# Hybrid decoder layer on eight cores: the prompt's heads as pairs of 64x64 matrices in place of block-diagonal 128x128 ones, with doubled buffers and a new written order

## The edit

**Operands.** The block-diagonal tiles go, with `pool_by_head`, `pool_P_bd` and `pool_P_U`. PE reads `Xs`, `KHk`, `KHb`, `rp`, `vv`, `Hp`, `Ub` and `Vst` directly, and each product of a head pair becomes two of 64x64, head 0 on the array's upper left quarter and head 1 on its lower right one (`by_head`). The centred copy `Vc` goes; `Y` uses the first 64 columns of `Vst`. Results become half as wide: `NT` and `N` share one bank and one DVE operation, `N2` and `NT2` one bank and one ACT copy, `Ktk` and `Ktb` likewise (`Kt`); `TT`, `TTf` and `AkT` have 256 elements instead of 512. In branch B one POOL copy `Cb` of 260 elements stands for `Cbd` and `nbd`.

**Buffers.** `NN`, `TT`, `AkT`, `Wb` and `Ub` exist once more, by the parity of the chunk, and the waits on them reach back two chunks.

**Order.** `SECTION` is written anew. Stages per section stay the same but for `bd` (gone) and `A`, which has five parts in place of four.

```diff
+def by_head(pe, out, lhsT, rhs, start=True, stop=True):
+
+    for e in range(2):
+        i = mm(pe, out(sl_(e)), lhsT(sl_(e)), rhs(sl_(e)), start=start, stop=stop)
+    return i
...
 def pe_P_L(k, g, l):
-    pe, m, QA, QV, cur = k.nc.tensor, k.m, k.QA, k.QV, k.NN[(l - 1) % 2]
+    pe, m, QA, QV, cur = k.nc.tensor, k.m, k.QA, k.QV, k.NN[g % 2][(l - 1) % 2]
...
-    if l < 5:
-        pb = v4(QA.fill(pe, "NT2", g, l))
-        for hp in range(4):
-            i = mm(pe, pb[:, hp, :], cur[:, 1, hp, :], cur[:, 0, hp, :])
-        i.then_inc(QA.full, 1)
-    pb = v4(QA.fill(pe, "N2", g, l))
+    pb = QA.fill(pe, "N2", g, l).rearrange("p (a h t) -> p a h t", a=2, h=4)
     for hp in range(4):
-        i = mm(pe, pb[:, hp, :], cur[:, 0, hp, :], cur[:, 1, hp, :])
+        if l < 5:
+            by_head(pe, lambda r: pb[r, 0, hp, :], lambda r: cur[r, 1, hp, :], lambda r: cur[r, 0, hp, :])
+        i = by_head(pe, lambda r: pb[r, 1, hp, :], lambda r: cur[r, 0, hp, :], lambda r: cur[r, 1, hp, :])
     i.then_inc(QA.full, 1)
...
 def pe_P_mn(k, s, m_):
...
-        mm(pe, pb[:, hp, :], k.Cbd[:, hp, :], k.qs[:, hp, :], start=True, stop=False)
+        by_head(pe, lambda r: pb[r, hp, :], lambda r: k.Cb[r, hp, 0:64], lambda r: k.qs[r, hp, :], start=True, stop=False)
...
 def act_P_L(k, g, l):
...
-    elif g:
-        act.wait_ge(*QV.filled("TT", g - 1, 6))
-    if l < 5:
-        pb = QA.take(act)
-        act_f(act, nxt[:, 0, :, :], v4(pb), AF.Copy).then_inc(*A.frees(QA))
+    elif g > 1:
+        act.wait_ge(*QV.filled("TT", g - 2, 6))
+    h = slice(0, 512) if l < 5 else slice(256, 512)
     pb = QA.take(act)
-    act_f(act, nxt[:, 1, :, :], v4(pb), AF.Copy).then_inc(*A.frees(QA))
+    act_f(act, nxt[:].rearrange("p a h t -> p (a h t)")[:, h], pb[:, h], AF.Copy).then_inc(*A.frees(QA))
...
 def dve_P_H(k, g):
...
-    if g > 1:
-        v.wait_ge(*m.at("Hbd", g - 2))
+    if g:
+        v.wait_ge(*k.QA.filled("Y", g - 1))
...
-def pool_P_bd(k, g_):
...
-    for src, dst in ((k.Xs, k.Xbd[p]), (k.KHb, k.Kbbd), (k.KHk, k.Kkbd), (k.vv, k.Vbd)):
-        i = pool_by_head(k, dst, src[s % 2][:, :, 64 * c:64 * c + 64])
-    i.then_inc(*G.put("bd", g_))
...
 SECTION = """
-L:-1:4 norm:1 qk:0:1 md:-1:1 og:0:0 T:-1:5 ii:0 mf:-1:1 W:-1 L:-1:5 bd:0 v:0 head:1:1 head:1:0 mn:-1:1 T:-1:6 A:0:0 head:1:2 A:0:1
...
+norm:1 za:-1:1 md:-1:1 U:-2 T:-1:5 mf:-1:1 qk:0:1 og:0:0 A:0:0 L:-1:5 ii:0 mn:-1:1 H:-2 A:-1:1 A:-1:3 T:-1:6 L:0:1 mb:-1:1
...
```

More of the change, by code:

```diff
@@ L323, in memory_prompt @@
     k.pLt = two("pLt", (128, 4, 4))
[L325 to L331, removed]
+    four = lambda n, shape: [two(f"{n}{q}_", shape, BF16) for q in range(2)]
+    k.NN, k.TT, k.TTf = four("NN", (128, 2, 4, 64)), four("TT", (128, 4, 64)), two("TTf", (128, 4, 64), BF16)
+    k.AkT, k.Ain, k.Vst, k.Kt = (two(n, shape, BF16) for n, shape in (
+        ("AkT", (128, 4, 64)), ("Ain", (128, 2, 4, 64)), ("Vst", (128, 4, 65)), ("Kt", (128, 2, 4, 64))))
+    k.Wb, k.Ub = two("Wb", (128, 4, 65), BF16), two("Ub", (128, 4, 65), BF16)
+    k.Hm, k.Ht, k.Hp = sb("Hm", (128, 4, 65)), sb("Ht", (128, 4, 65)), two("Hp", (128, 4, 65), BF16)
     k.y, k.sqy, k.zs = sb("yh", (128, 4, 256)), sb("sqy", (128, 512), BF16), sb("zs", (128, 4, 256), BF16)
@@ L1712 @@
[L1712 to L1715, removed]
@@ L1850, in pe_P_A @@
         i.then_inc(QV.full, 1)
     elif part == 1:
-        pb = v4(QA.fill(pe, "Ktk", g))
+        pb = QA.fill(pe, "Kt", g).rearrange("p (a h t) -> p a h t", a=2, h=4)
         for hp in range(4):
-            i = mm(pe, pb[:, hp, :], Kk[:, hp, :], k.identb[:])
-        i.then_inc(QA.full, 1)
[L1856 to L1860, removed]
@@ L1861, in pe_P_A @@
-        for hp in range(4):
-            i = mm(pe, pb[:, hp, :], Kb[:, hp, :], k.identb[:])
+            by_head(pe, lambda r: pb[r, 0, hp, :], lambda r: Kk[r, hp, :], lambda r: ident[r, r])
+            i = by_head(pe, lambda r: pb[r, 1, hp, :], lambda r: Kb[r, hp, :], lambda r: ident[r, r])
         i.then_inc(QA.full, 1)
     elif part == 2:
+        pb = QV.fill(pe, "AkT", g)[:, 0:256].rearrange("p (h t) -> p h t", h=4)
+        for hp in range(4):
+            i = by_head(pe, lambda r: pb[r, hp, :], lambda r: Kk[r, hp, :], lambda r: X[r, hp, :])
@@ L1872, in pe_P_A @@
         for hp in range(4):
[L1873 to L1877, removed]
+            i = by_head(pe, lambda r: pb[r, hp * 65:(hp + 1) * 65], lambda r: V_[r, hp, :], lambda r: k.cen[r, :])
         i.then_inc(QA.full, 1)
 def pe_P_L(k, g, l):
-    pe, m, QA, QV, cur = k.nc.tensor, k.m, k.QA, k.QV, k.NN[(l - 1) % 2]
+    pe, m, QA, QV, cur = k.nc.tensor, k.m, k.QA, k.QV, k.NN[g % 2][(l - 1) % 2]
     if l == 1:
```

187 lines of the change are left out of this document (84 added, 103 removed).

## The program it belongs to

```python
def step(S, inp):
    rt, dt, kt, vt, kkt, at = inp
    sk = jnp.einsum('bhij,bhj->bhi', S, kkt)
    S = (S * dt[:, :, None, :] - sk[..., :, None] * (kkt * at)[..., None, :]
         + vt[..., :, None] * kt[..., None, :])
    return S, jnp.einsum('bhij,bhj->bhi', S, rt)
...
y = head_layernorm(y, ln_w, ln_b, RWKV_GN_EPS)
out_a = (y_a * jax.nn.silu(z_a)).astype(x.dtype)
```

## Where the time went without the edit

| | us |
|---|---|
| median of 3 runs | 1603.38 |
| lowest and highest | 1600.84, 1609.51 |
| the profiled execution | 1602.97 |
| its span on the slowest core (core 0) | 1601.9 |
| spans of the other cores | 1579.8 to 1601.0 |
| mean granted TensorE clock, core 0 | 0.866 |

### One profiled run, no edit

One profiled execution on the slowest core, in us unless ns is written; L12 is line 12 of the kernel. 1 busy time (PEld: TensorE's weight loads), 2 busy tenths in 40 slices (PEclk: granted clock), 3 DMA queues, 4 the chain that ended last, 5 costly groups with the idle time before them and its releaser, 6 DMA issues.

```text
span 1601.9 us, 38648 instructions; the slowest of 8 cores (1579.8 to 1601.9 us)
## 1 busy us (share of the span) xinstructions
...
## 2 busy tenths in 40 slices
...
GB/s 209 222 189 134 162 42 107 120 93 106 75 149 192 126 80 100 131 161 153 172 148 182 148 164 164 185 120 161 159 178 146 183 144 143 163 166 104 166 132 176
DMA packets 134955, 234.59 MB, mean 146 GB/s; under 512 B 43018, under 2 KB 44491, under 8 KB 134204
## 3 DMA queue, kind: packets, MB, share of 16 engines
...
...
## 4 chain that ended last, share of the span: by engine, by line
PE 49%; DVE 22%; issue 10%; DMA 7%; ACT 7%; POOL 2%; SPq 2%; DVEq 1%; ACTq 0%; POOLq 0%
PE pv L185 33%; PE pa L185 16%; DVE sb_acc L177 3%; DMA sb_stg<-wblk 3%; DMA sb_wf<-w_ada 2%; DVE sb_nd L167 2%; ACT L194 1%; SPq L1599 1%; DVE sb_xh L172 1%; DVE sb_xp L177 1%; DVE sb_yh L167 1%; DMA sb_wr<-wblk 1%; POOL sb_Vbd L167 1%; DVE sb_kap L177 1%; DMA sb_XY<-n 1%
## 5 line engine op out<-in xcount | busy, mean ns | idle before, releaser
L185 PE MATMUL pv<-sb_hTp,sb_wr 128*128 128x256 bf16 x2112 | 274.8, 288 | 24.9 <-DVE sb_Ain L167 23.4
L185 PEld LDWEIGHTS pv<-sb_hTp,sb_wr 128*128 128x128 bf16 x2112 | 210.5, 103 | 64.6 <-issue 30.9
L185 PE MATMUL pa<-sb_hTp,sb_wr 128*128 128x256 bf16 x1024 | 136.2, 292 | 0.0
L194 ACT ACTIVATE sb_NN<-pa 128x512 bf16<-128x512 f32 x186 | 107.1, 597 | 32.9 <-PE pa L185 32.7
L177 DVE SCALAR_TENSOR_TENSOR sb_acc<-sb_QKr,sb_pconv,sb_acc 128x256 f32<-128x256 f32 x192 | 110.3, 615 | 12.5 <-ACT sb_acc L194 2.6
L185 PEld LDWEIGHTS pa<-sb_hTp,sb_wr 128*128 128x128 bf16 x1024 | 104.6, 105 | 21.8 <-issue 4.1
L167 DVE TENSOR_TENSOR sb_TT<-sb_TT,pv 128x512 bf16<-128x512 bf16 x128 | 88.1, 688 | 32.0 <-PE pv L185 12.5
L167 POOL TENSOR_TENSOR sb_Ubd<-sb_Ub,sb_k_blocksel 128x512 bf16<-128x512 bf16 x32 | 33.4, 1043 | 255.3 <-DVE sb_Ub L181 168.5
L194 ACT ACT_TABLE_LOAD x64 | 82.1, 1283 | 31.3 <-PE pa L185 12.9
L185 PE MATMUL pv<-sb_sT,sb_wf 128*128 128x17 f32 x384 | 82.4, 375 | 5.6 <-DMA sb_wf<-w_ada 4.9
L185 PEld LDWEIGHTS pv<-sb_sT,sb_wf 128*128 128x128 f32 x384 | 82.3, 333 | 5.8 <-issue 5.8
...
## 6 DMA issues: line engine op xcount, KB each, us to landing
...
```

The lines of the kernel that those rows point to most:

```text
L185: return pe.matmul(out, lhsT=lhsT, rhs=rhs, start=start, stop=stop, skip_group_check=True)
L194: return act.activation(out=out, in_=in_, func=func, scale=scale, **kw)
```

## Timing with the edit

Faster: a run takes 8.9% less time than it did.

| | before | after |
|---|---|---|
| median (lowest to highest) | 1602.69 us (1600.84 to 1609.51) | **1463.79 us** (1454.11 to 1475.49) |
| profiled execution | 1602.97 us | 1454.11 us, span 1453.1 |
| one section of the prompt | 129.6 us | 111.0 us |
| VectorE, TensorE, ScalarE, POOL busy in it | 114.2, 111.5, 96.4, 46.7 us | 93.2, 106.2, 84.3, 13.5 us |

The ratio is 0.911 (0.905 to 0.916): 139 us less, where 118 were forecast. The busy times before are those of the seven whole sections, 525 to 1432 us; the earlier trace rows shows one period of them.

A forecast was written before the change was run, and what follows sets the result against it. Nearly full VectorE, with TensorE waiting in order, was taken to bound the kernel. Periods of 113.4 (VectorE) and 118 us (TensorE at 0.88 fill) gave 116, 13.6 less over 8.66 periods: 118 us off, 1485 us; 8-in-10 range 1433 to 1568.

The forecast's parts named there:

- VectorE's direct part: VectorE's operations on halved results (`TT`, `TTf`, `AkT`, `NT` with `N`, first `TT`): 80 us less, 10.0 per section.
- The time lost to POOL: VectorE's SBUF operations slowed by POOL's copies: 6 us per section regained, between 2.9 and 8.6.
- The pair's price: TensorE's time per pair of 64x64 products: 0.040 us, between 0.030 and 0.060, a gain of 3.7 us per section.
- The changes of shape: TensorE's switches of block shape: 59 more per section at 0.12 us, at most 7.1 us, taken as 5.
- TensorE's need: TensorE's bare time per section at full clock, by starts: 102.5 us before, 104 after.
- The other way to the period: Period as VectorE's need of 98 us plus its unchanged idle time of 15.4 us: 113.4 us.
- the one place at `Ain`: Six `acc` operations on VectorE collide with POOL's copies and delay `Ain` for TensorE: 5.6 us of each period.
- Part 4: Chains and order: powers 0.6 us shorter on 20 levels per section, `bd` gone, two chunks' powers can alternate.
- The waits elsewhere: Rival: in the new order TensorE keeps its waits but for 5.6 us; period 125.5 us, 1567 us; chance 0.12.
- All engines fitting together: Rival: TensorE filled to 0.98 thanks to shorter chains; period 106 us, 1399 us; chance 0.09.
- Pairs that don't overlap: Rival, slower: 64x64 pairs on TensorE cost above 0.061 us; at 0.070, period 134 us, 1644 us; chance 0.04.
- a lower clock: Rival, slower: quarter-array products and gaps lower TensorE's clock grant from 0.92; at 0.80, 1632 us; chance 0.04.

The follow-up runs named there:

- the shortened copies in the kernel before: Kernel before, with each of POOL's block-diagonal copies writing two elements instead of 512, waits unchanged: 1542.96 us, ratio 0.959.
- the two kernels under the old order: Changed kernel with the previous stage order, without and with POOL's 512-wide copies put back into unread tiles: 1533.84 us and 1584.73 us.
- the grouped: Changed kernel with `mn` and `md` writing the four 64x64 pairs first, the eight 128x64 products behind them: 1453.43 us, ratio 0.902.
- the opposite form: Changed kernel with each 64x64 product in `mn` and `md` followed by its own 128x64 product: 1510.00 us, ratio 0.937.
- the old order: Changed kernel's code and buffers with the stages in the sequence of the kernel before, `bd` left out: 1533.84 us, ratio 0.956.
- the last experiment: Changed kernel with `mn` and `md` grouped by block shape and five more 64x64 groups moved beside others of that shape: 1448.55 us, ratio 0.900.

## Afterwards

### Why the prediction was right, and where its sizes were off

Direction, size and range held; one term on VectorE, one on TensorE and the method of one of the two sums did not. Step by step:

**VectorE's direct part** was right. 10.0 us per section were forecast; by the groups' rows 9.8 are gone: `TT` and `TTf` 5.3, `AkT` 1.1, one of two operations on `NN` 2.7, the first `TT` 0.7.

**The time lost to POOL was mis-sized.** 6 us per section were taken, with 8.6 as upper bound. It is 10.5 by the shortened copies in the kernel before, 11.9 by the two kernels under the old order. The bound allowed the other groups with SBUF sources as much as `acc` and `sg` together, without reading them; they lose 5.8 and 8.5 us against 4.7 and 3.8 (under the old order `xh` goes from 0.75 to 1.28 us, `Xs` from 0.69 to 1.05). VectorE came to 93, not 98.

**ScalarE** was forecast near 83 us and stands at 84.3; the table loads went from 64 to 78 where two more per section, 16, were counted. POOL is at 13.5, forecast 15.

**The pair's price** was taken at 0.040 us between 0.030 and 0.060; it is 0.031. The lower end was the right one: a pair costs what one 65-column product costs in the earlier trace rows. That is 480 x 0.009 = 4.3 us per section. Weight loads don't set the pace: 64x64 ones show 0.108 us, the full ones 0.100 (rows of the page of the changed kernel above), and eight pairs still start in 0.22 us. The Trainium skill's page "TensorEngine Tiling (Array Packing)" says that column tiling excludes the fast weight load (restrictions, feature incompatibilities); no slowdown by it shows in these rows.

**The changes of shape** were right: 59 more at 0.12 us were forecast at 5 us, not all of them on a busy TensorE. In the trace there are 51 more (70 before, 121 after), or 58 if blocks of 72 and 8 rows don't count as shapes of their own; at 0.095 us that is 4.8 to 5.5 us. The Trainium skill's page "TensorEngine Tiling (Array Packing)" says that a change of the tiling mode drains TensorE (key properties of the tiling modes). The trace agrees: each change costs 0.095 to 0.12 us, and the grouped and the opposite form agree on 0.12 once the lost overlap is taken off.

**TensorE's need** therefore is some 99 us by starts, not 104. Divided by the fill that I had taken, 0.88, it gives 112.5 us. The other way, VectorE's 93.2 with its idle time of 15.4, gives 108.6. Their middle is 110.6, and 111.0 was measured: so the 5 us by which the period was missed come from the two mis-sized terms, the time lost to POOL and the pair's price, about alike. They also explain the time: 8.66 x 5 = 43 us less, 0.11 of a period more at the ends of the prompt, 12 us, together 31 below 1485, and the profiled execution took 1454; the median lies 10 above that.

**The other way to the period was wrong as a method.** "VectorE keeps its idle time of 15.4 us" gives 95.0 + 15.4 = 110.4 us for the old order, where 121.2 was measured. VectorE's idle time is not a constant: it grows to 26.2 us there, since the order decides how long TensorE waits, for `oA` and `sqy` and in the chain of `TT` and `NN`. The prediction laid 5.6 of its 13.6 us on the one place at `Ain`. That place is gone in both orders, but half of the gain came from another part of the change, the new order with its doubled buffers, which Part 4 describes and gives hardly a number. That the sum came out near is luck in this step: the fill of 0.88 was carried over from VectorE to TensorE without a reason, and it is what the new order gave (0.89); in the old order it is 99 / 121.2 = 0.82.

**The rivals.** The waits elsewhere (21.5 us per section) are what the old order has, 121.2 - 99 = 22; the new one leaves 111 - 99 = 12. All engines fitting together (106 us) wasn't reached; even the last experiment is at 109.0. Pairs that don't overlap and a lower clock were both refuted: 0.031 us, and 0.97.
